# Stick-breaking on ScalarE: exponential of the sums ahead of the logarithm

**Trace summary.** One profiled execution on the slowest core, in us unless ns is written; L12 is line 12 of the kernel. 1 busy time (PEld: TensorE's weight loads), 2 busy tenths in 40 slices (PEclk: granted clock), 3 DMA queues, 4 the chain that ended last, 5 costly groups with the idle time before them and its releaser, 6 DMA issues.

```text
span 3063.6 us, 44860 instructions; the slowest of 8 cores (3037.3 to 3063.6 us)
## 1 busy us (share of the span) xinstructions
PE 2446.8 (80%) x13616; PEld 970.6 (32%) x13616; DVE 1877.9 (61%) x3277; ACT 1666.8 (54%) x1885; POOL 339.0 (11%) x428
## 2 busy tenths in 40 slices
PE   4688878867777677767775656899999989899999
PEld 2343333332222222222221111344434434344444
DVE  5877767772999999999999998331313132232311
ACT  5575757652899899989997998211111111111110
POOL 2211111100000000000002000202020212122100
PEclk9899989868899989989997898999999999999999
DMA  7401111001000000000016000748382938373653
GB/s 209 108 29 41 48 35 46 22 12 24 1 1 1 11 1 1 1 11 1 1 26 126 1 1 13 131 85 147 66 162 73 158 84 142 85 129 97 110 104 82
DMA packets 66757, 185.86 MB, mean 61 GB/s; under 512 B 6112, under 2 KB 18400, under 8 KB 66528
## 3 DMA queue, kind: packets, MB, share of 16 engines
q0 software_dynamic: 39200, 110.64, 21.7%
q1 hardware_dynamic: 27328, 72.37, 7.3%
HBM read 268.44 MB, written 20.97 MB: 94 GB/s over the span
## 4 chain that ended last, share of the span: by engine, by line
PE 52%; ACT 21%; issue 12%; DVE 7%; DMA 6%; ACTq 0%; POOLq 0%; DVEq 0%; SPq 0%; POOL 0%
ACT E L688 11%; PE pz L588 10%; PE po L569 4%; DMA ring<-wgu 4%; PE pz L447 4%; PE po L574 4%; PE pc L569 4%; PE pc L574 4%; PE po L303 4%; ACT X L703 3%; PE pz L540 3%; PE pz L338 2%; PE po L477 2%; PE pz L413 1%; PE po L498 1%
## 5 line engine op out<-in xcount | busy, mean ns | idle before, releaser
L688 ACT ACTIVATE E<-pz 128x2048 bf16<-128x2048 f32 (+1 forms) x288 | 513.4, 1783 | 19.0 <-PE po L477 10.6
L891 DVE TENSOR_TENSOR E<-E,X 128x1024 bf16<-128x1024 bf16 (+1 forms) x576 | 380.9, 662 | 0.4 <-ACT X L703 0.4
L694 ACT ACTIVATE L<-L 128x1024 bf16<-128x1024 bf16 (+1 forms) x288 | 291.1, 1011 | 89.6 <-DVE L L922 84.6
L588 PE MATMUL pz<-Wd,actT 128*128 128x512 bf16 x1408 | 306.3, 379 | 1.1 <-DVE actT L994 1.1
L461 PE MATMUL pc<-L,sl 128*128 128x512 bf16 (+1 forms) x512 | 201.1, 393 | 116.4 <-ACT X L703 114.7
L703 ACT ACTIVATE X<-pc 128x1024 bf16<-128x1024 f32 (+1 forms) x288 | 278.5, 967 | 12.3 <-PE pc L463 9.5
L646 ACT ACTIVATE expS<-pz 128x768 bf16<-128x768 f32 (+1 forms) x192 | 178.4, 930 | 180.9 <-PE pz L338 180.4
L899 DVE TENSOR_SCALAR E<-E 128x1024 bf16<-128x1024 bf16 (+1 forms) x576 | 215.3, 416 | 71.7 <-ACT E L688 66.2
L994 DVE TENSOR_TENSOR actT<-po,sg 128x512 bf16<-128x512 f32 x88 | 60.9, 692 | 293.8 <-PE po L574 293.8
L463 PE MATMUL pc<-L,tri 128*128 128x512 bf16 (+1 forms) x576 | 224.1, 400 | 4.1 <-ACT X L703 4.0
L1110 POOL DMA_DIRECT2D ring<-wgu x176 | 95.8, 544 | 1147.3 <-PE pc L574 579.5
(11 more groups left out here) (129 smaller groups left out, 3818.5 us busy)
## 6 DMA issues: line engine op xcount, KB each, us to landing
ring<-wgu POOLq DMA_DIRECT2D x176, 512.0 KB, 5.9
xs<-x SPq DMA_DIRECT2D x32, 512.0 KB, 5.8
cs<-rope SPq DMA_DIRECT2D x32, 512.0 KB, 3.9
xf<-x SPq DMA_DIRECT2D x32, 512.0 KB, 8.5
out<-xf SPq DMA_DIRECT2D x32, 512.0 KB, 2.6
Wp<-w_pairs POOLq DMA_DIRECT2D x8, 768.0 KB, 9.4
Wd<-w_down POOLq DMA_DIRECT2D x2, 2816.0 KB, 41.7
oA_d<-oAt POOLq DMA_DIRECT2D x32, 128.0 KB, 2.2
```

The lines of the kernel that those rows point to most:

```text
L588: ins = e.matmul(banks[ny % 2], lhsT=actT[:, fc, blk(b4)], rhs=Wd[:, fc, ts(half)], start=(fc == 0), stop=(fc == NFC - 1))
L688: e.activation(out=E2[t % 5][:, :, :, q0:512], in_=pz[:, :, :, q0:512], func=AF.Exp).then_inc(a_E, 1)
L694: e.activation(out=L2[t % 3][:, :, q0:512], in_=L2[t % 3][:, :, q0:512], func=AF.Ln, bias=1.0, scale=1.0).then_inc(a_sp, 1)
L891: e.tensor_tensor(out=E, in0=E, in1=X2[t % 2][:, :, q0:512], op=ALU.mult).then_inc(d_A, 1)
```

**Old kernel.**

| quantity | value |
|---|---|
| time, median of 3 runs | 3068.79 us (3054.73 to 3221.1) |
| time of the profiled execution | 3065.15 us |
| span of its slowest core | 3063.6 us |
| spans of all cores | 3037.3 to 3063.6 us |
| PE busy | 2446.8 us (80%) |
| DVE busy | 1877.9 us (61%) |
| ACT busy | 1666.8 us (54%) |
| 1100 to 1300 us: PE, DVE, ACT busy | 147.0, 183.7, 185.8 us, granted clock 0.94 |
| 1300 to 1500 us: PE, DVE, ACT busy | 143.0, 183.6, 181.4 us, granted clock 0.92 |
| 1500 to 1700 us: PE, DVE, ACT busy | 130.6, 185.7, 170.6 us, granted clock 0.85 |

**Computes.**

```python
z = einsum('bhqd,bhkd->bhqk', qblk, k) * scale
causal = (kpos[None, :] < qpos[:, None])[None, None]
log_beta = log_sigmoid(z)
log_keep = where(causal, log_sigmoid(-z), 0.0)
suffix = cumsum(log_keep, axis=3, reverse=True) - log_keep
a = where(causal, exp(log_beta + suffix), 0.0)
out = einsum('bhqk,bhkd->bhqd', a, v)
```

**Change tried.** In ACT's loop over the steps, the call of X for step t-2 is moved ahead of the call of L for step t-1. Nothing else is changed: the waits inside E, L and X, their buffers and shapes, and the programs of the other engines stay.

```diff
         for t in range(NS + 2):
             if t < NS:
                 E(t)
+            if 0 <= t - 2 < NS:
+                X(t - 2)
             if 0 <= t - 1 < NS:
                 L(t - 1)
-            if 0 <= t - 2 < NS:
-                X(t - 2)
             if t - 2 in unit_at:
                 unit(unit_at[t - 2])
```

**Forecast.** ACT and DVE, both nearly full, wait on each other in the stick-breaking stage. At most 84.6 us of L waits go, limited by DVE's 57.2; 0.7 of that is 40: 3068.8 - 40 = 3029 us, range 2990 to 3068.

**After the run.** Faster: a run takes 0.52% less time than it did.

With X ahead of the logarithm the kernel takes 3051.47 us (median of 22 runs) against 3067.81 us before (22 runs); the ratio is 0.9948 with a 95% interval of [0.9933, 0.9962]. The medians count every run; the ratio counts the fast runs alone, without the slow ones (up to 3270 us), in which part of the cores show a lower granted clock. That is about 16 us faster, a gain clear of noise and less than half of the forecast one. The profiled execution has a span of 3048.6 us on its slowest core, against 3063.6.

The account below looks back on a forecast made before the run.

Parts of the forecast that it names:

- The mechanism: ACT, stick-breaking stage: X (967 ns) ahead of the logarithm fills ACT's 0.28 us gap in the step shown; L finds input ready.
- Its wait for DVE's sum: ACT's logarithm: 84.6 of its 89.6 us behind idle time ended by DVE's sum; at most these 84.6 us go.
- DVE's idle time for E: DVE waiting for ACT's big exponential, 57.2 us; DVE must be able to follow, so this limits the gain.
- That many waits stemmed from the masked steps: The 85 L waits average 0.9 us against 0.28 in a plain step; in masked steps order gives little.
- 0.7 of 57.2 us: Share of DVE's idle time for E taken as the gain: 40 us, from 3068.8 to 3029 us.
- X's inputs were ready 0.4 to 0.6 us early: Step shown: column sum ended at 1313.54, second product at 1313.72, ACT free at 1314.13.
- The way to slower: Low TensorE clock or projection units delay column sums; X and L lose 0.3 us in 170 of 288 steps: about 3120 us.

**Why the prediction was right in direction and wrong in size.**

The forecast was a gain of 40 us, to 3029 us, in a range of 2990 to 3068; measured was 3051.5 us, inside the range, with a gain of about 16 us.

**The main cause.** In the stick-breaking stage ACT takes three functions in each step: the big exponential E, the logarithm L and the exponential of the sums X. Before the change ACT and DVE formed a ring: DVE's sum needed E, the logarithm needed the sum, and the next E but one stood behind the logarithm and X in ACT's order. The ring took 7.44 us for two steps, and a plain step (one without a mask) cost 3.75 us on average, in the last head pair and clear of masked steps. Moving X ahead of the logarithm took X out of this path, and such a step now costs 3.61 us. That is ACT's own work: it needs that long with every input ready and no idle time, so in such a step no order gives more. With half of the logarithm's work left out on top of the new order, the plain step fell to 3.42 us, which is DVE's own work, and the stage (first E to last X, median of the cores) from 1134 to 1072.5 us. At the steps at the diagonal DVE's own work is the limit: leaving the mask multiplications out took 38 us off the stage. The order itself is worth 18 us in the stage, or 21 us without masks.

**What was right.** The mechanism: X could fill the gap in front of the logarithm, and the logarithm then found its input ready. Its wait for DVE's sum fell from 84.6 to 3.9 us. The gain also stayed below DVE's idle time for E, which the forecast took as the most that could come back: this wait fell by 17.1 us (66.2 to 49.1), and the stage by 17.4 us on the same core. That many waits stemmed from the masked steps was right as well: without masks the old order has 51.2 us of them instead of 84.6.

**The step that failed.** The forecast took 0.7 of 57.2 us, DVE's idle time for E in most of the stage, as recoverable: 40 us. The size of that share was a guess, and it is the term that was mis-sized: 17 us came back, 0.26 of the 66.2 us of the whole stage. In a plain step ACT has 3.61 us of work and DVE 3.41, so DVE must idle about 0.2 us per step whatever the order; over the 224 plain steps that is some 45 us, an estimate, and 49.1 us were left. Only cutting ACT's work took that away (7.8 us left with half of the logarithm left out). Both paces could be read from the trace of before, in steps without an idle gap on the engine:

```profile
1310.83 0.75 DVE L899 TENSOR_SCALAR E<-E 128x1024 bf16<-128x1024 bf16 x2
...
1314.24 0.76 DVE L899 TENSOR_SCALAR E<-E 128x1024 bf16<-128x1024 bf16 x2
...
1316.28 1.87 ACT L688 ACTIVATE E<-pz 128x2048 bf16<-128x2048 f32 x1
...
1319.89 1.89 ACT L688 ACTIVATE E<-pz 128x2048 bf16<-128x2048 f32 x1
```

From E to E ACT takes 3.61 us, from clip to clip DVE takes 3.41. Against these stood the ring, 7.44 us for two steps. The ring minus the slower engine, 3.72 - 3.61 = 0.11 us, over 224 plain steps gives about 25 us, an estimate, and not 40.

**The lost wait came back as another.** The forecast saw that X's inputs were ready 0.4 to 0.6 us early in one plain step, and built the gain on it. X now stands 90.5 us behind idle time, 45.1 for column sums and 43.1 for DVE's second product. The experiments show that these are not what holds the time. With a third buffer for X the second kind went, and the logarithm waited 44.8 us for DVE's sum instead; with the column sums placed ahead of the projection units on TensorE the first kind fell to 14.8 us, and other waits of ACT grew by 25 us. The stage moved by 7 and 3 us.

**The way to slower** that the forecast named (late column sums make X and L lose 0.3 us in 170 steps) did show itself, as 57 waits of 45 us together. It did not cost its price of some 50 us: taking 30 us of these waits away by the earlier column sums changed the stage by 3 us.

**Still open.** The last head pair, which has no projection units beside it, gained 8 us (294.6 to 286.5 us), the other three about 4 each. The units' place on TensorE is not the reason, since the change of their place gave 3 us in all. ACT's copies for the units are a part of it: in plain steps clear of masked ones that hold such a copy, ACT was almost at its own work before (4.12 us, against 4.08 after), so the order had little to give there; in those without a copy the means were 3.78 to 3.84 us before and 3.66 to 3.78 after. TensorE's clock may be another part. After the change, those without a copy took 3.64 to 3.70 us where the granted clock stayed at 1.00 in the step and the 4 us before it, and 4.1 us on average in the 38 of 360 in which it was lower; before the change a lower clock went with no longer step (3.63 to 3.86 us, against 3.79 to 3.83). Over the whole stage the granted clock was 0.90 before and 0.92 after. Neither the copies nor the clock were tried by a run.

**What to carry to other kernels.**

When two nearly full engines wait for each other, neither list of waits is what a new order can win. Read three paces from the trace: one step with no idle time on the first engine, one on the second, and the ring as it runs; the ring minus the slower of the two engines is about what a new order can win in such a step (here 0.11 us from the two steps shown, and 0.14 on average over 20). Steps in which one of the engines is already at its own work win nothing. And a wait that moves to the next instruction of the same engine, at the same work of the other, has won only what lies between.

**What the runs showed of the hardware.**

Recorded durations add up to more than the engine's pace. In the plain step before, E, L and X are recorded with 1.87, 1.06 and about 1.0 us, 3.94 together, while ACT runs the three every 3.61 us; DVE's seven are recorded with about 4.0 us and run every 3.41. The next instruction starts before the record of the last has ended: after the change X starts at 1761.61 us, E's record lasts until 1761.82. The Trainium skill, Perfetto Trace Analysis, Optimizing Scalar/DVE Operations, says of an instruction's data-access overhead that its profiled latency is about twice the engine's busy time, because the write acknowledgement overlaps with the next instruction; the trace agrees in that the records overlap, by some 0.1 us an instruction here, but does not show the cause. The records of E, X and L even grew with the change, from 1783, 967 and 1011 to 1799, 994 and 1028 ns on average, while the plain step became shorter. So the pace of a saturated step, not the sum of its durations, is the engine's own work.

The Trainium skill, Perfetto Trace Analysis, Optimization Strategy, reads a gap that repeats on the engine that should be saturated as a possible lack of buffers. Here a gap of 0.88 us repeated in front of X at masked steps and ended at a buffer's release, but a third buffer in the main moved it to the next instruction (X's wait for the product went from 43.1 to 1.5 us, the logarithm's for the sum from 3.9 to 44.8).
